# Squared lengths of the query heads: four wide products with ones as stationary side and four transposes, in place of 32 single-column products

### Which function is being tuned?

```python
def _l2norm(x):
    return x * lax.rsqrt(jnp.sum(x * x, axis=-1, keepdims=True) + EPS)
...
    qkv = _causal_conv_silu(b_qkv, conv_w)
    bq, bk, bv = jnp.split(qkv, [B_QK, 2 * B_QK], axis=-1)
    bq = _l2norm(bq.astype(jnp.float32).reshape(B, S, GDN_HEADS, GDN_DK))
    bk = _l2norm(bk.astype(jnp.float32).reshape(B, S, GDN_HEADS, GDN_DK))
    ...
    o_b = _gated_delta_rule(bq, bk, bv, g, beta)
    y_b = _rms_norm(o_b, gdn_norm).reshape(B, S, B_V).astype(h.dtype)
```

### What does the change do?

The squares of the four pairs of query heads go to the place of `attn`, 128 x 2048, which is free then. When all are there, behind the `bv` product and the transposes of the second half of the attention, TensorE makes four fp32 products with a 128 x 32 block of ones as the stationary side and 512 columns of squares as the moving side; product j writes 32 equal rows, partitions 32j to 32j + 31 of one bank. ScalarE copies this bank to `sq`, TensorE turns it in four 128 x 128 transposes behind the second query-key Gram matrix, and VectorE reads one of each 32 equal columns, with both scalings in one instruction. ScalarE no longer waits for TensorE before it squares.

```diff
@@ -86,7 +86,8 @@
 C_INV_I, C_SGN_A, C_SGN_I, C_ONE, C_EPS, C_NEGHALF = (C_INV_A + n for n in range(1, 7))
 N_FIRST = C_NEGHALF + 16
 C_AFTER, C_UPTO, C_IDXBIAS = (N_FIRST + n * P for n in range(3))
-N_CONST = C_IDXBIAS + P
+C_ONES = C_IDXBIAS + P
+N_CONST = C_ONES + BLOCK
 
 R_CONV, R_MEM, R_GDN, R_DT, R_ALOG = 0, 96, 104, 105, 113
 N_PARAM = 121
@@ -218,7 +219,7 @@
         after = const_t[:, C_AFTER:C_AFTER + P]
         upto = const_t[:, C_UPTO:C_UPTO + P]
         idx_bias = const_t[:, C_IDXBIAS:C_IDXBIAS + P]
-        one = const_t[:, C_ONE:C_ONE + 1]
+        ones = const_t[:, C_ONES:C_ONES + BLOCK]
         eps_col = const_t[:, C_EPS:C_EPS + 1]
         neghalf = const_t[:, C_NEGHALF:C_NEGHALF + 16]
         ident_b = constb_t[:, 0:P]
@@ -259,13 +260,14 @@
         t_block_low = sq_t[SOLVERS:2 * SOLVERS, :].rearrange("p (i j) -> p i j", i=BLOCK)
         t_psum = psum[0:SOLVERS, 5:7, :].rearrange("p b (j i) -> p (b j) i", i=BLOCK)
         t_diagonal = psum[0:SOLVERS, 5:7, :].rearrange("p b n -> p (b n)")[:, 0::BLOCK + 1]
-        ss_psum = psum[:, 7, 0:32].rearrange("p (c b) -> p c b", c=TILES)
         t_tmp = y_t[0:SOLVERS, 1024:1280]
         own = y_t[:, 1280:1792].rearrange("p (h n) -> p h n", h=4)
         v_new = grp(decay_t)
         k_dec = h_t[:, 0:1024].rearrange("p (h n) -> p h n", h=G_HEADS)
         state = h_t[:, 1024:2048].rearrange("p (h n) -> p h n", h=G_HEADS)
         o_tok = grp(m_t)
+        q_squares = attn_t[:, 0:2048].rearrange("p (j n) -> p j n", j=4)
+        q_sums = sq_t[:, 0:512]
         kT = kd_t[:, :].rearrange("p (g t) -> p g t", g=KV_HEADS)
         v_tok = v_t[:, :].rearrange("p (c d) -> p c d", c=TILES)
         sel_bias = selb_t[:, :].rearrange("p (c s) -> p c s", c=TILES)
@@ -714,15 +716,21 @@
                 pe.matmul(misc[:, 40:48], upto, g_tok[:, 1, :], start=True, stop=True)\
                     .then_inc(pe_gdn.sem, mark(pe_gdn, "g_sums"))
 
-                def squares(j):
-
-                    pe.wait_ge(*act_conv.at(layer, ("sq", j)))
-                    for b in range(2):
-                        for c in range(TILES):
-                            mm = pe.matmul(misc[:, 16 * c + 2 * j + b:16 * c + 2 * j + b + 1],
-                                           sq[:, j % 2, b * S + c * P:b * S + (c + 1) * P], one, start=True, stop=True)
-                    mm.then_inc(pe_gdn.sem, mark(pe_gdn, ("squares", j)))
-
+                def squares():
+
+                    o = claim("q_sums", (act_gdn, "q_sums"), (1,), False)
+                    pe.wait_ge(*act_conv.at(layer, ("sq", 7)))
+                    for j in range(4):
+                        mm = pe.matmul(o[BLOCK * j:BLOCK * (j + 1), :], ones, q_squares[:, j, :], start=True, stop=True)
+                    mm.then_inc(pe_gdn.sem, mark(pe_gdn, "q_sums"))
+
+                def sums_turned():
+
+                    o = claim("q_turned", (dve_gdn, "o_eps"), (2,), False)
+                    pe.wait_ge(*act_gdn.at(layer, "q_sums"))
+                    for n in range(4):
+                        tr = pe.transpose(o[:, n * P:(n + 1) * P], q_sums[:, n * P:(n + 1) * P], ident)
+                    tr.then_inc(pe_gdn.sem, mark(pe_gdn, "q_turned"))
 
                 for i in range(4):
                     wide(("bk", i), h, (dve_conv, ("tap", 0, i)))
@@ -767,7 +775,6 @@
 
                 for i in range(4):
                     wide(("bv", i), h, (dve_conv, ("tap", 0, 8 + i)), ((2, 3, 4, 0)[i],))
-                    squares(4 + i)
                     if i == 2:
                         softmax_transposes()
                     if i < 2:
@@ -776,12 +783,15 @@
                             gram("kk", g, 0, ((0, 1, 5, 6)[g],))
 
                 second_half_transposes()
+                squares()
                 turn[0] = 3
                 hold("t_block", (5, 6), (act_gdn, "t_block"))
                 beside = range(5)
                 pe.wait_ge(*dve_conv.at(layer, ("silu", 7)))
                 for g in range(4):
                     gram("kq", g, 8, beside)
+                    if g == 1:
+                        sums_turned()
                     wide(("ga", g), h, (act_gate, ("ga", g)), beside)
 
                 def attended():
@@ -1459,10 +1469,7 @@
 
                 def conv_square(j):
                     act.wait_ge(*dve_conv.at(layer, ("silu", j)))
-                    if j >= 6:
-
-                        act.wait_ge(*pe_gdn.at(layer, ("squares", j - 2)))
-                    nc.scalar.activation(sq[:, j % 2, :], flat(conv[:, 2 * j:2 * j + 2, :]), ACT.Square)\
+                    nc.scalar.activation(q_squares[:, j - 4, :], flat(conv[:, 2 * j:2 * j + 2, :]), ACT.Square)\
                         .then_inc(act_conv.sem, act_conv.mark(("sq", j)))
 
                 def conv_step(j):
@@ -1517,6 +1524,7 @@
                 for j in range(HEADS // 4):
                     copy(flat(pt1[:, 4 * j:4 * j + 4, :]), bank(("pt1", j)), pe_att, ("pt1", j), act_att, ("pt1", j), 2)
                 conv_step(11)
+                copy(q_sums, bank("q_sums"), pe_gdn, "q_sums", act_gdn, "q_sums", 2)
                 conv_step(12)
                 act.wait_ge(m_stored, 16 * BLOCKS * (layer + 1))
                 act.wait_ge(*pe_gdn.at(layer, ("decay", 1, 1)))
@@ -2114,9 +2122,7 @@
                         gram("kk", g, m_up, m_scale)
                 conv_step(10)
 
-                low_parts(ahead(("squares", 7), 2))
-                dve.wait_ge(*pe_gdn.at(layer, ("squares", 7)))
-                link(V.tensor_scalar(ss_kq[:, :, 8:16], ss_psum[:, :, 8:16], 4 * EPS, None, ALU.add), dve_gdn, "ss_q")
+                low_parts(ahead(("bv", 3), 2))
                 dve.wait_ge(*pool_gdn.at(layer, "rk"))
                 dve.wait_ge(*act_gdn.at(layer, "e_last"))
                 link(V.tensor_copy(rk_psum, rk), dve_gdn, "rk_psum")
@@ -2126,7 +2132,6 @@
                 link(V.tensor_tensor(d_k, beta, rk_psum, ALU.mult), dve_gdn, "d_k")
                 for j in range(11, 13):
                     conv_step(j)
-                V.tensor_scalar(o_eps, ss_kq[:, :, 8:16], DH * EPS, None, ALU.mult).then_inc(dve_gdn.sem, dve_gdn.mark("o_eps"))
 
                 def eliminate(steps):
 
@@ -2140,7 +2145,14 @@
                         link(ins, dve_gdn, "t_block" if k == BLOCK - 2 else ("rest", k))
 
                 for g in range(4):
+                    if g == 0:
+                        dve.wait_ge(*pe_gdn.at(layer, "q_sums"))
                     gram("kq", g, attn, rk)
+                    if g == 1:
+                        dve.wait_ge(*pe_gdn.at(layer, "q_turned"))
+                        V.tensor_scalar(o_eps.rearrange("p c (j b) -> p b c j", b=2),
+                                        bank("q_turned").rearrange("p (b c j r) -> p b c j r", b=2, c=TILES, j=4)[:, :, :, :, 0],
+                                        4 * EPS, DH * EPS, ALU.add, ALU.mult).then_inc(dve_gdn.sem, dve_gdn.mark("o_eps"))
                     if g == 0:
                         for held in plan.held.get((layer, "t_block"), []):
                             dve.wait_ge(*held[0].at(layer, held[1]))
@@ -2383,6 +2395,7 @@
         c[:, col] = inv[i % (d // 2)]
         c[:, sgn] = np.where(i % d < d // 2, 1.0, -1.0)
     c[:, C_ONE] = 1.0
+    c[:, C_ONES:C_ONES + BLOCK] = 1.0
     c[:, C_EPS] = EPS
     c[:, C_NEGHALF:C_NEGHALF + 16] = -0.5
     b = np.zeros((P, 5 * P), np.float32)
```

### What did one profiled run look like?

The page is one execution under the profiler, slowest core; times in us unless marked ns, Lnnn a source line. Parts: engine busy times, 40 slices in busy tenths (PEclk is TensorE's granted clock), DMA queues, the critical chain, the costliest instruction groups (busy, mean ns, idle before and its releaser), DMA issues.

```text
span 1091.1 us, 19039 instructions
## 1 busy us (share of the span) xinstructions
PE 1079.2 (99%) x7650; PEld 982.9 (90%) x7650; DVE 636.7 (58%) x1144; ACT 565.8 (52%) x892; POOL 685.0 (63%) x359
## 2 busy tenths in 40 slices
PE   8999999999999999999999999999999999999997
PEld 7999999998898988888899999999988979888886
DVE  6788579355655652445558877793647545324454
ACT  7645854434656544444464567644346554444443
POOL 4886758627684447755477858685278544586442
PEclk9999999999999999999999999999999999999999
DMA  7544545624653655555555545556265355556553
GB/s 293 174 156 136 178 142 163 175 82 155 194 164 131 207 193 183 187 191 189 177 175 169 165 136 171 147 163 155 73 198 191 102 178 187 182 186 193 187 182 113
DMA packets 63335, 183.33 MB, mean 168 GB/s; under 512 B 18576, under 2 KB 19088, under 8 KB 63248
## 3 DMA queue, kind: packets, MB, share of 16 engines
q1 hardware_dynamic: 47936, 172.48, 48.9%
q10 hardware_dynamic: 15312, 9.64, 3.3%
HBM read 179.47 MB, written 2.62 MB: 167 GB/s over the span
## 4 chain that ended last, share of the span: by engine, by line
PE 94%; DVE 2%; DMA 2%; ACT 1%; issue 0%; POOL 0%; SPq 0%; DVEq 0%; POOLq 0%; ACTq 0%
PE psum L525 22%; PE psum L527 21%; PE psum L526 21%; PE psum L554 12%; PE psum L555 6%; DMA sb_raw<-weights 2%; PE psum L699 1%; PE psum L739 1%; PE psum L1128 1%; PE psum L919 1%; PE psum L912 1%; PE psum L794 1%; PE psum L629 1%; PE psum L722 1%; DVE sb_low L422 0%
## 5 line engine op out<-in xcount | busy, mean ns | idle before, releaser
L422 POOL TENSOR_TENSOR sb_low<-sb_raw,sb_high 128x1024 fp32r<-128x1024 f32 x257 | 626.5, 2453 | 313.6 <-ACT sb_high L412 299.4
L412 ACT ACTIVATE sb_high<-sb_raw 128x1024 fp32r<-128x1024 f32 x322 | 340.2, 1061 | 379.5 <-DMA sb_raw<-weights 344.5
L525 PE MATMUL psum<-sb_h_both,sb_high 128*128 128x256 f32 x1096 | 311.3, 284 | 0.4 <-DVE sb_ff L2353 0.4
L527 PE MATMUL psum<-sb_h_both,sb_low 128*128 128x256 f32 x1096 | 309.6, 283 | 0.0
L526 PE MATMUL psum<-sb_h_both,sb_high 128*128 128x256 f32 x1096 | 308.7, 282 | 0.0
L525 PEld LDWEIGHTS psum<-sb_h_both,sb_high 128*128 128x128 f32 x1096 | 207.0, 189 | 2.1 <-DVE sb_ff L2353 0.8
L526 PEld LDWEIGHTS psum<-sb_h_both,sb_high 128*128 128x128 f32 x1096 | 206.8, 189 | 0.1
L527 PEld LDWEIGHTS psum<-sb_h_both,sb_low 128*128 128x128 f32 x1096 | 205.6, 188 | 0.0
L554 PE MATMUL psum<-sb_h_both,sb_high 128*128 128x512 f32 x544 | 191.8, 394 | 0.0
L555 PE MATMUL psum<-sb_h_both,sb_low 128*128 128x256 f32 x544 | 152.1, 280 | 0.0
L422 DVE TENSOR_TENSOR sb_low<-sb_raw,sb_high 128x1024 fp32r<-128x1024 f32 x65 | 94.2, 1449 | 83.3 <-ACT sb_high L412 83.0
(11 more groups left out here) (326 smaller groups left out, 1764.5 us busy)
## 6 DMA issues: line engine op xcount, KB each, us to landing
sb_raw<-weights SPq DMA_DIRECT2D x322, 512.0 KB, 3.5
sb_pre_gain<-pre_gains ACTq DMA_DIRECT2D x6, 512.0 KB, 4.7
sb_post_gain<-post_gains ACTq DMA_DIRECT2D x6, 512.0 KB, 4.8
sb_kx<-mem SPq DMA_DIRECT2D x2, 512.0 KB, 4.7
sb_x<-x SPq DMA_DIRECT2D x1, 1024.0 KB, 10.8
t_dram<-sb_sq ACTq DMA_DIRECT2D x4, 256.0 KB, 2.9
out<-sb_x SPq DMA_DIRECT2D x4, 256.0 KB, 2.1
m_dram<-sb_m ACTq DMA_DIRECT2D x8, 64.0 KB, 2.1
```

Of the source, the lines that this page charges most:

```text
L412: nc.scalar.activation(high[:, n % HIGHS, :], raw[:, n % RAWS, :], ACT.Copy).then_inc(high_ready, 1)
L422: eng.tensor_tensor(low[:, k, :], raw[:, k, :], high[:, n % HIGHS, :].bitcast(F32), ALU.subtract).then_inc(low_ready[k], 1)
L525: pe.matmul(out, a[0], b[0], start=start, stop=False, **kw)
L527: return pe.matmul(out, a[1], b[0], start=False, stop=stop, **kw)
```

### How long did it take before?

| | |
|---|---|
| time, median of 3 | 1092.61 us (1092.46 to 1093.58) |
| span of the profiled execution (its own time) | 1091.1 us |
| PE busy | 1079.2 us, 99% of the span |
| PEld (weight loads, beside PE) | 982.9 us, 90% |
| DVE busy | 636.7 us, 58% |
| ACT busy | 565.8 us, 52% |
| POOL busy | 685.0 us, 63% |
| chain that ended last | PE 94%, DVE 2%, DMA 2%, ACT 1% |
| granted TensorE clock | 9 (full) in all 40 slices |

### Faster or slower?

Change in run time: +0.71%.

The changed kernel takes 1100.07 us (1099.54 to 1100.76) against 1092.53 us before: ratio 1.0071, 95% interval 1.0056 to 1.0085. It is slower by 7.5 us, where 1091.7 us was forecast.

What follows compares the result with a forecast made beforehand. TensorE was taken to bound the kernel, 99% busy at full clock. Per layer 2.15 + 0.2 + 0.45 - 3.24 = -0.44 us, about -0.9 us for two layers, gave 1091.7 us, range 1088.6 to 1094.4.

Steps and rivals of the forecast that it cites:

- Only TensorE's own time counts, and what ScalarE and VectorE gain has time before TensorE needs it, so nothing is added: Stretch of the query heads: TensorE 99% busy; ScalarE's 0.6 us copy and VectorE's read of the turned sums add nothing.
- The clock is full: Stretch of the query heads: TensorE has no idle time there and its granted clock is full.
- Removed: 3.24 us a layer; four transposes 0.45 us: Per layer, four groups of single-column products at 0.81 us go; four transposes cost half of eight taking 0.90 us.
- The four products overlap in part, five passes of 0.43 us and 0.2 us for the change of form, 2.35 us: New fp32 products: each second pass runs beside the next one's first, 2.15 us a layer, plus some 0.2 us.
- The 0.2 us for the form: New products: some 0.2 us a layer for entering and leaving the strip form, from 0.1 us longer steps around small products.
- The rival with all four together: New products all run at once: two passes, 0.86 us, sum -1.7 us a layer, 1089.1 us; chance about 0.3.
- What TensorE saves shortens the stage: Stretch of the query heads: TensorE's saving counts in full, -0.44 us a layer, about -0.9 us for two.
- VectorE keeps its pace: Block inversion: VectorE gains one read of the turned sums and has time before TensorE needs its results; nothing added.

### Why was the prediction wrong?

The main cause of the measured outcome (1100.07 us, where 1091.7 us was forecast) is a wait for a PSUM bank. The transposed sums were put into bank 2, and the third query-key Gram product, which follows them after one quarter of the `ga` product, uses bank 2 too. VectorE reads the sums behind its second Gram, which it starts at 176.76 us, about 9 us after TensorE finished that product, because the steps of the block inversion lie between. So TensorE stands still for 4.0 us in layer 0 and 4.9 us in layer 1, and then works for 5.4 and 4.2 us at 1.2 GHz (granted clock 0.66 over 175 to 185 us, 1.00 before the change), which costs 2.7 and 2.1 us more. Adding only this dependency to the kernel before, with its 32 single-column products, made it slower by 14.1 us (1106.39 against 1092.27 us); taking only this dependency out of the changed kernel, by using bank 7, made it faster by 8.8 us (1091.3 instead of 1100.07 us).

Point by point:

- *Only TensorE's own time counts, and what ScalarE and VectorE gain has time before TensorE needs it, so nothing is added.* This is the step that failed: VectorE's read of the turned sums, inside the block inversion, was put at nothing, and it costs 8.9 us of waits and 4.8 us of clock. The step asked whether the sums are wanted late (they are: the norm of the output comes far behind) and not when the place they lie in is wanted. The trace before the change showed VectorE's second Gram at 177.66 us, against 168.27 us for its product on TensorE, and the third product at 174.92 us. A read put behind that Gram can't come before about 178.7 us, and a bank that TensorE wants at 174.9 us then costs 3.8 us. In the view of waits this could not be seen, since the kernel before used the bank for nothing in between.
- *The clock is full.* It was, because TensorE had no pauses. In the waits of 4.0 and 4.9 us it fell, at a cost of 2.7 and 2.1 us. With the sums in bank 7 it fell behind waits of 2.2 us on the convolution taps (VectorE's multiply-adds of the convolution), at a cost of 1.7 us in each layer, though in the changed kernel it stayed full behind the same waits (2.1 and 2.2 us). The kernel before with the dependency alone, in which the clock cost 2.7 and 3.0 us, shows that the pause does this, not the narrow products.
- *Removed: 3.24 us a layer; four transposes 0.45 us.* The first was not measured by itself, but the records of the single-column products are gone; the transposes take 0.35 us from their start to the next work (167.77 to 168.12 us).
- *The four products overlap in part, five passes of 0.43 us and 0.2 us for the change of form, 2.35 us.* The direction was right, the size too cautious: 0.99 us, all eight passes in hardly more than the time of two. The 0.2 us for the form were misread: the 0.1 us longer step taken for it also stands behind an ordinary fp32 Gram product of the kernel before (162.44 to 162.64 us, where such steps are 0.12). The rival with all four together was the right one for this term, and its forecast of 1.7 us saved a layer is near what TensorE's own work shrank by (3.24 - 0.99 - 0.35 = 1.9 us). The Trainium skill's page "TensorE: Matmul & The Clock Gate", section "Measured speedup vs the span model", gives 2.38x for three strips of 32 columns and does not say for which type; by this trace four strips in fp32 gain 4 x 0.86 / 0.99 = 3.5x.
- *What TensorE saves shortens the stage.* It did not. Take as the stage what lies between the end of the first quarter of the `bv` product and the first 32 x 32 product. Coming 1.9 us earlier to the first query-key Gram product (24.77 against 26.69 us into the stage, at equal addresses), TensorE then waits 2.1 us for VectorE's taps, which still read the bank of the second one. With this bank moved too, the wait goes, others of 0.7 and 1.6 us follow in layer 0 on VectorE's read of the attention and before the block products, and the stage is still 2.0 us longer in layer 0 and 0.3 us in layer 1 than without the change (86.48 and 84.63 us against 84.50 and 84.29). VectorE comes even later (next point).
- *VectorE keeps its pace.* This lay behind the same step and did not hold either. With both banks moved it ends the block inversion 63.8 us into the stage there, against 62.4 us without the change at the same addresses, though the inversion itself takes 24.7 us in both. The traces show where this begins in layer 0: TensorE, ahead of its old time, is done with the weights earlier (ScalarE's rounding waits for it in both traces), so GpSimd starts on the next ones earlier, and VectorE's SiLU step that starts just behind it takes 2.57 instead of 0.69 us. From there the lateness runs through ScalarE's store of the key Gram blocks and its next rounding of weights (24.4 against 23.1 us into the stage), GpSimd's small product behind it (27.9 against 26.5) and VectorE's read of that (30.8 against 29.5). The changed kernel has the same long step (2.56 us). This chain is read from the traces; no run takes the collision out by itself.
- *Not seen at all: the ones shift all buffers behind the constants by 128 bytes.* That alone, tried on the kernel before, gives 1085.33 against 1092.27 us, 6.9 us faster, as the 256-column products start every 118.3 instead of 120.0 ns. Without this gift the change takes 1105.83 us. It hides about half of the loss.

The sum at equal addresses: the changed kernel is 14.7 us above the shifted kernel before (1100.07 - 1085.33). By the trace it is made of 8.9 us of waits on the sums, 4.8 us of clock behind them and 4.4 us of tap waits, less about 3.8 us of saved work: 14.3 us. With the sums in bank 7 the 8.9 and 4.8 us go, but the clock now falls behind the tap waits (3.4 us in the two layers together), which is one reason that 8.8 us were gained and not 13.7. The 6.0 us that remain (1091.3 - 1085.33) are, by the trace, 4.5 us of tap waits and these 3.4 us, less the 3.8 us of saved work, which leaves about 2 us for small waits on ScalarE and the weight stream; these were not measured one by one, and moving the taps' bank did not bring a clear gain (1091.07 us). Why four of ten executions of that last kernel took 1100.4 to 1103.1 us at a mean granted clock of 0.986, and the other six 1087.9 to 1091.1 us at 0.998, is open.

### What carries over to other kernels?

When a small result goes into a shared PSUM bank, look up on the timeline when its reader runs and when the engine that writes wants the bank next; that the result is needed late says nothing about the bank. When TensorE has run without pauses, a wait can cost more than its length: here the waits of 4.0 and 4.9 us brought 2.7 and 2.1 us of lower clock with them. Time saved on one engine also moves the work of the others: look on the timeline for what will start earlier with it, and beside what. And when a change makes a buffer longer, time the old kernel with the same padding: here the padding was worth 6.9 us, almost the whole measured difference of 7.5 us, the other way.

### What did the runs show of the hardware?

- Four fp32 products with 32 stationary columns each, on the four 32-row strips of PSUM, ran together: their first passes started 7 ns apart, and so did their second ones. The eight records of 512 columns took 0.99 us, where two ordinary ones take 0.86 us.
- Moving the buffers up by 128 bytes per partition changed the spacing of 256-column products from 120.0 to 118.3 ns, in both directions of the test (before with padding 118.3, changed without it 120.0). Which operand's address does it, and which other shifts would, was not tried.
- TensorE's granted clock fell to its lower level for 6.8 us in pauses of 4.0 to 5.0 us, and for 3.4 us in or behind three pauses of 2.2 us; behind other pauses of 2.1 to 2.4 us it stayed full. At 0.50 TensorE made 25 product records in 5 us instead of 44 or 45.
- Some VectorE instructions that started while GpSimd formed low parts ended only when or shortly after GpSimd's did: 2.57 and 2.56 instead of 0.69 us for the SiLU step (ending 0.55 us after GpSimd's), and 2.42 instead of 0.17 us for one on 128 x 8 elements in the changed kernel at the old addresses (0.02 us after).
